# Convolution inputs transposed by VectorE in blocks, the first FFN low half moved ahead of a weight split, and SSD sums fetched in parts

## The chip, the cores and the metric

One core of one Trainium2 chip runs the whole program. The metric is device time in microseconds of one execution, lower is better. TensorE is called PE, VectorE DVE, ScalarE ACT, GpSimd POOL and SyncE SP, as in the profile.

## The reference, cut to what matters

Two stacks of two layers each run over one sequence of 256 tokens with 1024 channels in float32. Each layer is a gated FFN (`f1`), a mixer (`m`) and a second FFN (`f2`). The mixer of the second stack has three branches: an SSD (state space) branch, a retention branch and an attention branch. The part that the change touches is the SSD branch and every FFN:

```python
def ssd_mixer(z, xbc, dt_raw, conv_w, conv_b, dt_bias, a_log, d_skip, norm_g):
    xbc = jax.nn.silu(causal_dwconv(xbc, conv_w, conv_b))     # 4 taps along the tokens, 1536 channels
    xs, bm, cm = jnp.split(xbc, [1024, 1280], axis=-1)
    ...
    da = jnp.moveaxis(dt * a, 2, -1)
    a_cs = jnp.cumsum(da, axis=-1)                             # the "sums", 16 heads, 2 chunks of 128
    seg = a_cs[..., :, None] - a_cs[..., None, :]
    lmat = jnp.exp(jnp.where(causal, seg, -jnp.inf))
    cb = jnp.einsum('bclgn,bcsgn->bcgls', cm, bm)
    y_diag = jnp.einsum('bcgjls,bcsgjp->bclgjp', cb[:, :, :, None] * lmat, xdt)
    ...
def swiglu(u, w1, w3, w2):
    return (jax.nn.silu(u @ w1) * (u @ w3)) @ w2               # 2816 hidden channels
```

## The kernel before, in words

Every weight matrix comes from DRAM in units of 128 x 2048 float32 (1 MB), queued by SP in a fixed order into five slots `raw`. For each unit ACT writes a rounded high half `w_hi` (four slots) and DVE writes the remainder `w_lo` in place of `raw`. PE then does three matmuls for each product (high by high, high by low, low by high), all through the helper at L684. One unit is 24 matmuls of 512 columns: 4 row tiles of the weights, 2 halves `r` of the tokens, 3 products. The semaphore `unit_used` gives a unit's slots back to ACT and SP. Each engine runs its own list of work, written out by hand, strictly in order; `through(u)` in a mixer's list splits all units up to `u` of that mixer.

**FFN.** Eleven steps of 256 hidden channels. A step has two gate/up units (into PSUM `work`) and one down unit (into PSUM `acc`). `hidden` multiplies silu(gate) by up. `turn_blocks` (L1880) transposes the 256 x 256 product with 16 DVE block transposes of 32 partitions x 128 elements. `hidden_halves` writes the high half `yt_hi` (ACT, L1370) and the low half `yt_lo` (DVE, L1870) of the result, and PE's down matmuls wait for the latter. In step 0, both ACT and DVE split units `u+4` and `u+5` before `hidden_halves(0)`; in every later step one unit is split ahead of it. Unit `u+4` holds the down weights of step 0, `u+5` the gate/up weights of step 2.

**The second stack's mixer.** 56 units. Those that matter here are 30 to 35 (projection `xbc`, three chunks of 512 channels), 36 to 39 (`br_a`, the attention branch's output, two chunks), 40 to 43 (`z`, two chunks), 44 to 47 (`gate_s`). PSUM `acc` is used in two pairs of banks. `br_a` chunk 0 and `z` chunk 0 use pair 0, `br_a` chunk 1 and `z` chunk 1 use pair 1; PE may write a pair again only when DVE has read it (`gated`). The `xbc` chunks are copied by ACT from PSUM to `S["rows"]` with tokens on partitions. The convolution wants channels on partitions: PE transposes 24 tiles (`turn_xbc`, L691) into six `work` banks, ACT takes each bank twice (`take_xbc`: one scaled copy for each of two tiles into `S["conv"]`, L1621, and a plain copy into `S["padded"]`, L1622), and DVE adds three shifted taps (`convolve`, 12 instructions for four tiles, L2230). `conv_silu` (ACT, L1648) follows for each group of four tiles, and PE turns groups 0 and 1 back (`turn_xs`, L1149) between units of `z`. DVE's order there is: `through(40)`, `convolve(0)`, `through(41)`, `gated` of `br_a` 0, `mix_a(0)`, `convolve(1)`, `gated` of `br_a` 1, `through(42)`, `convolve(2)`, `through(43)`, `mix_a(1)`, `through(44)`, `rows_xs(0)`, `through(45)`, `rows_xs(1)`, the `cb` masks, `through(46)`, `scaled` (L2334), and then the weights of the 16 heads (`weights`, L2303). PE's matmuls `carried` (L1170), after unit 44, wait for `scaled`.

The cumulative sums (16 KB) are stored to DRAM by ACT's queue and read back, spread over all partitions, into `after` with four DMAs of 512 KB (L1640). `after` lies on `yt_hi` and `yt_lo`, so the DMAs wait until `br_a` is done. POOL subtracts each row's start and clips at zero (L660, two instructions for a head), ACT takes the exponential for each head (`decays`, L1667) and DVE multiplies by `cb` (`weights`). Six head slots `seg` are reused, so an exponential for head `hd` waits for PE's head `hd - 6`.

## Time and profile before

| | us |
|---|---|
| median of 3 runs | 2473.92 |
| lowest, highest | 2473.02, 2474.35 |
| profiled execution: its own time | 2475.39 |
| profiled execution: span of the trace | 2473.6 |
| PE busy | 2449.8 |
| DVE busy | 1848.1 |
| ACT busy | 1277.1 |
| POOL busy | 146.3 |

The span is the time from the first to the last instruction in the trace; the profiled execution's own time is 1.8 us longer. "Idle before" is the time that an engine stood still ahead of an instruction, with the engine and tile that ended the wait behind an arrow. Matmuls overlap on PE: one is shown as 390 ns long, but the next one starts 0.23 us after it. Tiles of the mixers all lie in one tensor, `field`.

### The profile page before, as it was taken

How to read it: one execution, taken by the hardware profiler on the slowest of the kernel's cores; microseconds unless marked ns; L12 is line 12 of the kernel's file. 1: busy time of each engine (PE TensorE's matmuls, PEld its weight loads, DVE VectorE, ACT ScalarE, POOL GpSimd, SP SyncE). 2: the span in 40 equal slices, each digit the busy share in tenths (PEclk: the TensorE clock that was granted, in tenths of full speed). 3: DMA queues.
4: the chain of work that ended last, by engine and by line, in shares of the span. 5: the costliest groups of instructions: out<-in, count | busy, mean ns of one | idle time of the engine just before them, and what ended most of it. 6: DMA issues, size and time to landing. Idle time of an engine off the chain costs nothing.

```text
span 2473.6 us, 30287 instructions
## 1 busy us (share of the span) xinstructions
PE 2449.8 (99%) x11626; PEld 2030.0 (82%) x11626; DVE 1848.1 (75%) x2898; ACT 1277.1 (52%) x1695; POOL 146.3 (6%) x160
## 2 busy tenths in 40 slices
PE   9999999999999999999999999999999999999999
PEld 7888888888888888788888888788888888888887
DVE  7775678778856788788657678878877657597876
ACT  5445654454457544544566655544544567564543
POOL 0000000000000000000100032000000100050000
PEclk9999999999999999999999999999999999999999
DMA  7775456555654566566654554665666644555563
GB/s 248 217 253 172 154 175 197 189 188 188 231 185 146 178 188 200 196 224 200 207 167 147 177 193 151 191 192 187 198 195 201 208 152 151 180 191 162 190 197 123
DMA packets 311390, 463.31 MB, mean 187 GB/s; under 512 B 18432, under 2 KB 208208, under 8 KB 310992
## 3 DMA queue, kind: packets, MB, share of 16 engines
q1 hardware_dynamic: 307280, 452.90, 56.5%
q10 hardware_dynamic: 3968, 8.49, 1.1%
q8 instruction: 93, 1.52, 0.2%
q14 instruction: 49, 0.40, 0.1%
HBM read 457.10 MB, written 4.23 MB: 187 GB/s over the span
## 4 chain that ended last, share of the span: by engine, by line
PE 91%; DVE 4%; ACT 2%; DMA 1%; issue 1%; SPq 0%; DVEq 0%; ACTq 0%
PE acc L684 52%; PE work L684 33%; DVE w_lo L1720 2%; DVE field L1880 2%; PE work L691 1%; DMA raw<-w_in_dram 1%; ACT w_hi L1229 1%; PE work L891 1%; PE acc L925 1%; PE work L909 1%; ACT xt_hi L1293 1%; PE work L719 0%; ACT field L1260 0%; PE acc L1182 0%; PE acc L1181 0%
## 5 line engine op out<-in xcount | busy, mean ns | idle before, releaser
L1720 DVE TENSOR_TENSOR w_lo<-raw,w_hi 128x2048 fp32r<-128x2048 f32 (+1 forms) x416 | 946.5, 2280 | 354.1 <-ACT w_hi L1229 350.7
L1229 ACT CAST w_hi<-raw 128x2048 fp32r<-128x2048 f32 (+1 forms) x416 | 789.7, 1904 | 320.7 <-PE acc L684 108.6
L684 PE MATMUL work<-w_hi,xt_hi 128*128 128x512 f32 x1408 | 549.4, 390 | 3.3 <-DVE xt_lo L1751 3.2
L684 PE MATMUL work<-w_hi,xt_lo 128*128 128x512 f32 x1408 | 548.5, 390 | 0.0
L684 PE MATMUL work<-w_lo,xt_hi 128*128 128x512 f32 x1408 | 548.4, 389 | 0.0
L684 PE MATMUL acc<-w_hi,yt_hi 128*128 128x512 f32 x1088 | 429.0, 394 | 9.5 <-DVE yt_lo L1870 9.5
L684 PE MATMUL acc<-w_hi,yt_lo 128*128 128x512 f32 x1088 | 424.0, 390 | 0.0
L684 PE MATMUL acc<-w_lo,yt_hi 128*128 128x512 f32 x1088 | 423.5, 389 | 0.0
L1880 DVE STREAM_TRANSPOSE field<-field 32x128 f32<-32x128 f32 x1280 | 387.4, 303 | 19.1
L684 PE MATMUL acc<-w_hi,xt_hi 128*128 128x512 f32 (+2 forms) x864 | 336.7, 390 | 0.0
L684 PE MATMUL acc<-w_hi,xt_lo 128*128 128x512 f32 (+2 forms) x864 | 330.6, 383 | 0.0
L684 PE MATMUL acc<-w_lo,xt_hi 128*128 128x512 f32 (+2 forms) x864 | 330.2, 382 | 0.0
L684 PEld LDWEIGHTS work<-w_hi,xt_hi 128*128 128x128 f32 x1408 | 264.7, 188 | 60.0 <-DVE w_lo L1727 2.9
L684 PEld LDWEIGHTS work<-w_hi,xt_lo 128*128 128x128 f32 x1408 | 264.6, 188 | 55.2
L684 PEld LDWEIGHTS work<-w_lo,xt_hi 128*128 128x128 f32 x1408 | 264.6, 188 | 54.3
L684 PEld LDWEIGHTS acc<-w_hi,yt_hi 128*128 128x128 f32 x1088 | 204.3, 188 | 55.0 <-issue 14.2
L684 PEld LDWEIGHTS acc<-w_hi,yt_lo 128*128 128x128 f32 x1088 | 204.2, 188 | 43.3
L684 PEld LDWEIGHTS acc<-w_lo,yt_hi 128*128 128x128 f32 x1088 | 204.5, 188 | 40.7
L1370 ACT CAST yt_hi<-field 128x512 fp32r<-128x512 f32 x80 | 49.7, 622 | 315.3 <-DVE field L1880 315.3
L1301 ACT ACTIVATE field<-work,rs 128x256 f32<-128x256 f32 x176 | 83.5, 475 | 222.4 <-PE work L684 222.1
L684 PEld LDWEIGHTS acc<-w_hi,xt_hi 128*128 128x128 f32 x864 | 162.7, 188 | 32.5 <-issue 2.7
L684 PEld LDWEIGHTS acc<-w_hi,xt_lo 128*128 128x128 f32 x864 | 162.5, 188 | 32.3
(181 smaller groups left out, 1676.1 us busy)
## 6 DMA issues: line engine op xcount, KB each, us to landing
raw<-ffn_w_dram SPq DMA_DIRECT2D x262, 512.0 KB, 4.5
raw<-w_in_dram SPq DMA_DIRECT2D x208, 512.0 KB, 4.5
raw<-w_ffn_in_dram SPq DMA_DIRECT2D x176, 512.0 KB, 4.7
raw<-w_ffn_out_dram SPq DMA_DIRECT2D x88, 512.0 KB, 4.4
raw<-w_branch_dram SPq DMA_DIRECT2D x48, 512.0 KB, 4.4
raw<-w_out_dram SPq DMA_DIRECT2D x32, 512.0 KB, 4.2
bias<-b_gate_dram SPq DMA_DIRECT2D x10, 512.0 KB, 6.8
raw<-w_branch_pool_dram SPq DMA_DIRECT2D x8, 512.0 KB, 4.2
```

What stands on the lines that cost most here:

```text
L684: last = nc.tensor.matmul(out, x[:, kt, k], y, start=start and n == 0, stop=stop and n == 2)
L691: last = nc.tensor.transpose(work[bank][:, (2 * t + r) * P:(2 * t + r + 1) * P], src[:, r, c + t * P:c + (t + 1) * P], ident[:, :])
L891: last = nc.tensor.matmul(banks[s][0][:, j * 256:j * 256 + cols], q(i + j)[half_rows, r * P:(r + 1) * P], k(i + j)[half_rows, 0:cols], sta ...
L909: last = nc.tensor.transpose(bank[:, (s * nk + kt) * P:(s * nk + kt + 1) * P], e(g, r, hp)[:, s, kt * P:(kt + 1) * P], ident[:, :])
L925: last = nc.tensor.matmul(acc[2 * pair + i // 2][64 * s:64 * s + 64, j * 256 + r * P:j * 256 + (r + 1) * P], v[:, kt, kv(i) * 64:kv(i) * 6 ...
L1229: nc.scalar.copy(w_hi[:, slot, 0:n], raw[:, at, 0:n]).then_inc(hi_split[slot], 1)
L1293: last = nc.scalar.activation(xt_hi[:, kt, r * P:(r + 1) * P], banks[pair][:, t * P:(t + 1) * P], ACT.Copy, scale=vec[:, g + kt:g + kt + 1])
L1301: nc.scalar.activation(act_gate[:, r, :], work[2 + r][:, 0:NARROW], ACT.Silu, scale=rs[:, r:r + 1]).then_inc(silu_ready, 1)
L1370: nc.scalar.copy(yt_hi[:, k:k + 2, :], hid_t).then_inc(hidden_hi, 1)
L1720: nc.vector.tensor_tensor(w_lo[:, at, 0:n], raw[:, at, 0:n], w_hi[:, slot, 0:n].bitcast(F32), ALU.subtract).then_inc(unit_split[slot], 1)
L1880: last = nc.vector.transpose(dst[:, :, :, 32 * i:32 * i + 32], src[:, :, :, 32 * o:32 * o + 32])
```

## The change

- **Convolution inputs.** PE's 24 transposes and the six `work` banks go. A new DVE `turn_xbc(c)` transposes one chunk of 512 channels from `S["rows"]` straight into `S["padded"]`, with 16 block transposes of 32 partitions x 256 elements. `turn_xbc(0)` stands ahead of the splits of units 36 to 39, `turn_xbc(1)` behind `through(40)` and ahead of `convolve(0)`, `turn_xbc(2)` ahead of `convolve(1)`. ACT's `take_xbc(c)` now reads four tiles of `padded` into `S["conv"]`, and the six plain copies go. `take_xbc(2)` stands ahead of ACT's split of unit 43.
- **FFN, step 0.** On ACT and on DVE `hidden_halves(0)` now comes before the split of `u+5`.
- **Sums.** The four spreading DMAs are issued one at a time between other work of ACT; `conv_silu(1)` moves up. POOL uses one subtraction for a head and no longer clips. ACT clips with a Relu of the negated value and then takes the exponential, in six groups of heads (3, 3, 3, 3, 2, 2), two instructions for a group.

```diff
-     ("acs", 1), ("xbcT", 6), ("xsT", 4), ("cb", 2), ("mid", 2), ("turn_s", 4), ("turn_y", 4)],
+     ("acs", 1), ("xsT", 4), ("cb", 2), ("mid", 2), ("turn_s", 4), ("turn_y", 4)],
...
+HEADS = (0, 3, 6, 9, 12, 14, 16)
...
-                                for r in range(2):
-                                    last = nc.gpsimd.tensor_scalar(after[:, hd, r, :], after[:, hd, r, :],
-                                                                   starts[:, r, hd:hd + 1], 0.0, ALU.subtract, ALU.min)
-                                last.then_inc(after_ready, 1)
+                                nc.gpsimd.tensor_tensor(after[:, hd, :, :], after[:, hd, :, :],
+                                                        starts[:, :, hd:hd + 1].broadcast_to([P, 2, P]), ALU.subtract) \
...
-                def turn_xbc(pairs):
-                    for i in pairs:
-                        bank, n = count("work", 1, l, "xbcT", i)
-                        pe.wait_ge(work_read[bank], n)
-                        transposes(bank, S["rows"], 2 * i * P).then_inc(work_filled[bank], 1)
...
-                pair, n = chunk_count(1, l, "xbc", 2)
-                pe.wait_ge(chunk_read[pair], n)
-                turn_xbc(range(4))
                 pair, n = chunk_count(1, l, "pv1")
                 pe.wait_ge(chunk_read[pair], n)
                 both("br_a", 0, 1, 36, yt)
-                turn_xbc((4, 5))
                 chunk("br_a", 1, 38, yt)
                 chunk("z", 0, 40)
...
                 split(u + 4)
-                split(u + 5)
                 for j in range(steps - 2):
                     hidden_halves(j)
-                    if j:
-                        split(u + 5 + 3 * j)
+                    split(u + 5 + 3 * j)
                     if j == 2 and stage == 0:
...
-                def take_xbc(i):
-                    bank, n = count("work", 1, l, "xbcT", i)
-                    act.wait_ge(work_filled[bank], n)
-                    for t in range(2):
-                        w = vec[:, 88 + 2 * i + t:89 + 2 * i + t]
-                        nc.scalar.activation(S["conv"](2 * i + t), work[bank][:, t * 256:(t + 1) * 256], ACT.Copy, scale=w)
-                    nc.scalar.copy(S["padded"][:, 2 * i:2 * i + 2, 3:2 * P + 3],
-                                   work[bank][:, :].rearrange("p (t n) -> p t n", t=2)).then_inc(work_read[bank], 1)
-                act.wait_ge(padded_ready, l + 1)
-                for i in range(4):
-                    take_xbc(i)
+                def take_xbc(c):
+                    act.wait_ge(padded_ready, 3 * l + c + 1)
+                    for t in range(4 * c, 4 * c + 4):
+                        last = nc.scalar.activation(S["conv"](t), S["padded"][:, t, 3:2 * P + 3], ACT.Copy,
+                                                    scale=vec[:, 88 + t:89 + t])
+                    last.then_inc(conv_begun, 1)
+                take_xbc(0)
                 through(41)
                 act.wait_ge(sums_ready, l + 1)
                 act.wait_ge(blk_loaded, 48 * depth + 96)
                 act.dma_start(bass.AP(a["scratch"].tensor, 0, [[2 * P, 16], [1, 2 * P]]), sums) \
                     .then_inc(sums_stored, 16)
-                for i in range(4, 6):
-                    take_xbc(i)
+                take_xbc(1)
+                through(42)
+                take_xbc(2)
                 through(43)
                 act.wait_ge(sums_stored, 16 * (l + 1))
                 slot, n = used_count(m + 39)
                 act.wait_ge(unit_used[slot], n)
-                for i in range(4):
+                def spread_sums(i):
                     act.dma_start(after[:, 4 * i:4 * i + 4, :, :],
                                   bass.AP(a["scratch"].tensor, 8 * P * i, [[0, P], [2 * P, 4], [P, 2], [1, P]])) \
                         .then_inc(sums_loaded[i], 16)
+                spread_sums(0)
...
                 conv_silu(0)
+                spread_sums(1)
+                conv_silu(1)
                 through(44)
+                spread_sums(2)
                 rows("z", 0, 41, S["z"], ACT.Silu)
                 through(45)
-                conv_silu(1)
+                spread_sums(3)
+                conv_silu(2)
                 through(46)
-                conv_silu(2)
                 rows("z", 1, 43, S["z"], ACT.Silu)
-                def decays(hds):
-                    for hd in hds:
-                        act.wait_ge(after_ready, l * 16 + (hd + 1))
-                        if hd >= 6:
-                            act.wait_ge(y_done, l * 16 + (hd - 5))
-                        w = S["seg"][:, hd % 6, :].rearrange("p (r q) -> p r q", r=2)
-                        nc.scalar.activation(w, after[:, hd, :, :], ACT.Exp).then_inc(decay_ready, 1)
+                def decays(i):
+                    first, end = HEADS[i], HEADS[i + 1]
+                    act.wait_ge(after_ready, l * 16 + end)
+                    x = after[:, first:end, :, :].rearrange("p h r q -> p (h r q)")
+                    nc.scalar.activation(x, x, ACT.Relu, scale=-1.0).then_inc(exponents_bounded, 1)
+                    act.wait_ge(exponents_bounded, (len(HEADS) - 1) * l + i + 1)
+                    if end > 6:
+                        act.wait_ge(y_done, l * 16 + (end - 6))
+                    w = S["seg"][:, first % 6:first % 6 + end - first, :].rearrange("p h q -> p (h q)")
+                    nc.scalar.activation(w, x, ACT.Exp, scale=-1.0).then_inc(decay_ready, 1)
...
-                decays(range(0, 3))
+                decays(0)
                 through(47)
-                decays(range(3, 6))
-                decays(range(6, 9))
+                decays(1)
+                decays(2)
                 through(48)
-                decays(range(9, 12))
-                decays(range(12, 14))
+                decays(3)
+                decays(4)
                 through(49)
                 gate(1, l, "gate_s", 0, S["gate"][:, :, 0:512], 8)
-                decays(range(14, 16))
+                decays(5)
...
                 split(u + 4)
-                split(u + 5)
                 for j in range(steps - 2):
                     hidden_halves(j)
-                    if j:
-                        split(u + 5 + 3 * j)
+                    split(u + 5 + 3 * j)
                     if j == 2 and stage == 0:
...
+                def turn_xbc(c):
+                    pair, n = chunk_count(1, l, "xbc", c)
+                    dve.wait_ge(chunk_read[pair], n)
+                    for i in range(4):
+                        src = S["rows"][32 * i:32 * i + 32, :, c * 512:(c + 1) * 512].rearrange("p r (t n) -> p t r n", t=4)
+                        for o in range(4):
+                            dst = S["padded"][32 * o:32 * o + 32, 4 * c:4 * c + 4, 3:2 * P + 3] \
+                                .rearrange("p t (r n) -> p t r n", r=2)
+                            last = nc.vector.transpose(dst[:, :, :, 32 * i:32 * i + 32], src[:, :, :, 32 * o:32 * o + 32])
+                    last.then_inc(padded_ready, 1)
...
+                turn_xbc(0)
                 through(39)
...
-                    for i in (2 * g, 2 * g + 1):
-                        bank, n = count("work", 1, l, "xbcT", i)
-                        dve.wait_ge(work_read[bank], n + 1)
+                    dve.wait_ge(conv_begun, 3 * l + g + 1)
...
+                turn_xbc(1)
                 convolve(0)
                 through(41)
                 gated(1, l, "br_a", 0, m + 37, B["gate"], 6)
                 mix_a(0)
+                turn_xbc(2)
                 convolve(1)
...
-                        dve.wait_ge(decay_ready, l * 16 + (hd + 1))
+                        i = min(i for i in range(len(HEADS) - 1) if hd < HEADS[i + 1])
+                        dve.wait_ge(decay_ready, (len(HEADS) - 1) * l + i + 1)
                         w = S["seg"][:, hd % 6, :]
                         tt(w, w, S["cb"][:, hd // 8, 0:2 * P], ALU.mult).then_inc(seg_ready, 1)
```

## Rows read from the trace of the kernel before

**Rows 1.** The page: busy time of the engines, share of the span, instructions

```profile
PE 2449.8 (99%) x11626; PEld 2030.0 (82%) x11626; DVE 1848.1 (75%) x2898; ACT 1277.1 (52%) x1695; POOL 146.3 (6%) x160
```

**Rows 2.** Waits of PE: us in total, times, longest

```profile
PE acc L684 <- DVE yt_lo L1870: 9.5, 8, 1.7
...
PE work L1149 <- ACT field L1648: 3.0, 2, 1.9
```

**Rows 3.** PE and DVE, timeline: start us, us, engine, line; first FFN step

```profile
1585.17 0.39 PE L684 MATMUL work<-w_hi,xt_lo 128*128 128x512 f32 x1
1587.25 0.47 PE L684 MATMUL acc<-w_hi,yt_hi 128*128 128x512 f32 x1 [1.69 <-DVE yt_lo L1870]
1587.56 0.40 PE L684 MATMUL acc<-w_lo,yt_hi 128*128 128x512 f32 x1
...
1576.93 5.05 DVE L1880 STREAM_TRANSPOSE field<-field 32x128 f32<-32x128 f32 x16
1582.01 4.50 DVE L1720 TENSOR_TENSOR w_lo<-raw,w_hi 128x2048 fp32r<-128x2048 f32 x2
1586.42 0.68 DVE L1870 TENSOR_TENSOR yt_lo<-field,yt_hi 128x512 fp32r<-128x512 f32 x1
```

**Rows 4.** ACT's timeline of the same step

```profile
1582.01 0.62 ACT L1370 CAST yt_hi<-field 128x512 fp32r<-128x512 f32 x1 [2.52 <-DVE field L1880]
1582.54 1.91 ACT L1229 CAST w_hi<-raw 128x2048 fp32r<-128x2048 f32 x1
1584.36 0.46 ACT L1301 ACTIVATE field<-work,rs 128x256 f32<-128x256 f32 x1
```

**Rows 5.** PE's timeline around the transposes of the convolution's inputs

```profile
1435.71 1.91 PE L691 MATMUL work<-ident,field 128*128 128x128 f32 x16
1437.38 0.48 PE L684 MATMUL acc<-w_hi,yt_hi 128*128 128x512 f32 x1
...
1442.92 1.04 PE L691 MATMUL work<-ident,field 128*128 128x128 f32 x8
```

**Rows 6.** Groups by line: count, busy us, mean ns, idle before, releaser

```profile
L1720 DVE TENSOR_TENSOR w_lo<-raw,w_hi 128x2048 fp32r<-128x2048 f32 (+1 forms) x416 | 946.5, 2280 | 354.1 <-ACT w_hi L1229 350.7
...
L1880 DVE STREAM_TRANSPOSE field<-field 32x128 f32<-32x128 f32 x1280 | 387.4, 303 | 19.1
...
L2230 DVE SCALAR_TENSOR_TENSOR field<-field,vec 128x256 f32<-128x256 f32 x72 | 30.2, 481 | 0.7
...
L2334 DVE TENSOR_TENSOR field<-field,sm 128x1024 f32<-128x1024 f32 x2 | 2.4, 1214 | 0.0
```

**Rows 7.** Windows: stretch, length, busy us of each engine, PEclk, DMA share, GB/s

```profile
1440.41:1488.03 47.62, 45.71 (x209) 37.95 (x208) 40.08 (x62) 29.92 (x44) 26.61 (x24) 0.96 0.59 205
2165.10:2210.34 45.24, 44.15 (x209) 36.62 (x208) 40.07 (x62) 29.98 (x44) 23.88 (x21) 1.00 0.61 210
1472.00:1476.00 4.00, 2.09 (x10) 2.00 (x10) 3.68 (x4) 4.00 (x7) 4.00 (x4) 0.76 0.70 222
```

**Rows 8.** DVE's timeline in that stage, first layer

```profile
1415.91 2.28 DVE L1720 TENSOR_TENSOR w_lo<-raw,w_hi 128x2048 fp32r<-128x2048 f32 x1
...
1437.97 2.29 DVE L1720 TENSOR_TENSOR w_lo<-raw,w_hi 128x2048 fp32r<-128x2048 f32 x1 [3.72 <-ACT w_hi L1229]
...
1486.89 1.22 DVE L2334 TENSOR_TENSOR field<-field,sm 128x1024 f32<-128x1024 f32 x1
```

**Rows 9.** PE's waits and the matmuls behind `scaled`, timeline

```profile
1474.00 1.92 PE L1149 MATMUL work<-ident,field 128*128 128x128 f32 x8 [1.91 <-ACT field L1648]
...
1488.85 1.88 PE L1170 MATMUL work<-field 128*128 128x512 f32 x4
...
2197.88 1.09 PE L1149 MATMUL work<-ident,field 128*128 128x128 f32 x8 [1.09 <-ACT field L1648]
```

**Rows 10.** ACT's timeline: the spreading DMAs, the late unit, the last exponentials

```profile
1455.05 2.02 ACTq L1640 DMA_DIRECT2D after<-scratch_dram  x4
...
1465.96 1.91 ACT L1229 CAST w_hi<-raw 128x2048 fp32r<-128x2048 f32 x1 [5.85 <-DMA raw<-w_in_dram]
...
1503.32 0.86 ACT L1667 ACTIVATE field<-after 128x256 f32<-128x256 f32 x2
```

**Rows 11.** POOL's timeline in the same stage

```profile
1461.42 37.50 POOL L660 TENSOR_SCALAR after<-after,sm 128x128 f32<-128x128 f32 x32 [86.93 <-DMA after<-scratch_dram]
```

**Rows 12.** Line L660 of POOL: count, ns min/median/max, first and last start

```profile
L660 POOL TENSOR_SCALAR after<-after,sm x64: 703/712/3776, 1461.4 to 2222.8; 128x128 f32<-128x128 f32 x64
```

More of the change, by code:

```diff
@@ L262, in build @@
         chunk_read = [sem(f"chunk_read{i}") for i in range(2)]
-        act_step = sem("act_step")
+        exponents_bounded = sem("exponents_bounded")
         dve_step = sem("dve_step")
@@ L284, in build @@
         padded_ready = sem("padded_ready")
+        conv_begun = sem("conv_begun")
         conv_ready = sem("conv_ready")
@@ L658, in _ @@
                                     pool.wait_ge(sums_loaded[hd // 4], 16 * (l + 1))
-                                for r in range(2):
-                                    last = nc.gpsimd.tensor_scalar(after[:, hd, r, :], after[:, hd, r, :],
-                                                                   starts[:, r, hd:hd + 1], 0.0, ALU.subtract, ALU.min)
-                                last.then_inc(after_ready, 1)
+                                nc.gpsimd.tensor_tensor(after[:, hd, :, :], after[:, hd, :, :],
+                                                        starts[:, :, hd:hd + 1].broadcast_to([P, 2, P]), ALU.subtract) \
+                                    .then_inc(after_ready, 1)
                             pool.wait_ge(mean_ready, mean_count(1, l, "s"))
@@ L2184, in mixer2 @@
                 through(33)
-                nc.vector.memset(S["padded"][:, :, 0:3], 0.0).then_inc(padded_ready, 1)
+                nc.vector.memset(S["padded"][:, :, 0:3], 0.0)
                 through(35)
+                def turn_xbc(c):
[8 more added lines that the diff above has]
+                    last.then_inc(padded_ready, 1)
                 dve.wait_ge(dt_exp_ready, l + 1)
```

## The prediction

> **What bounds the kernel now.** I read the busy times first: PE works 2449.8 of 2473.6 us, 99%, DVE 75%, ACT 52% [rows 1]. So time comes only from PE work taken out, or from PE's waits, and a longer list on another engine costs nothing until it becomes later than PE. Then PE's waits, longest first [rows 2]: eight waits for `yt_lo` (9.5 us together, once in each FFN) and two for `conv_silu` ahead of `turn_xs`. The change works on both places, and it takes PE work out in the `xbc` stage. There I read DVE's windows and timeline, since that is the engine that gets the work.
>
> **FFN, step 0.** In the step shown DVE ends its transposes at 1582.0, splits two units until 1586.4, and writes `yt_lo` until 1587.1; PE could have begun its down matmuls at 1585.4 (one step of 0.23 after 1585.17) and begins at 1587.25 [rows 3]. With one split (2.2 us) ahead, `yt_lo` starts at 1584.2 and ends at 1584.9. Its high half is there from 1582.6 [rows 4]. That is ahead of PE, so the whole wait goes. What is late next: on ACT the split of `u+5` now starts where it did before, 1582.5, but ahead of it stood nothing else, so `u+6` and the two silus come 1.9 us later, at 1584.4 and 1586.3 [rows 4]. DVE takes its two splits from 1584.9 to 1589.3, the same end as before (1589.2 in the trace), so the next step's hidden values are not later, and PE needs them only after 5.4 us of down matmuls. The split of `u+5` is done at 1587.1, needed at 1590.8. No later wait is made, and the FFN shows no other wait that could take the time back. Gain: the eight reported waits are 9.5 us [rows 2]. The report leaves out that a matmul normally overlaps its predecessor: start to start it is 2.08 instead of 0.23 us, and the next interval 0.31 [rows 3], so a wait of 1.69 costs 1.93. I take 0.25 more for each of the eight: 9.5 + 2.0 = **11.5 us gained**.
>
> **PE's transposes.** Sixteen take 1437.38 - 1435.71 = 1.67 us [rows 5], 0.104 each; 24 take 2.5 us in a layer, 5.0 in both. PE gets them back if it stays the bound there.
>
> **DVE's new work.** 48 block transposes of 32 x 256 in each layer. The trace has only 32 x 128, at 303 ns, sixteen in 5.05 us, so start to start 0.316 [rows 3, 6]. Bounds for twice the elements: 303 ns if the size costs nothing (16 x 0.316 = 5.1 us for a chunk), double if all of it is size (10.1 us). Which is nearer: DVE's float32 instructions take 1214 ns for 1024 elements and 2280 for 2048 [rows 6], a slope of 1.04 ns. 128 more elements at that slope are 133 ns: 437 ns, with the 13 ns between two of them 0.45, times 16 = **7.25 us for a chunk**, 21.7 for a layer. The Trainium skill (Vector Engine (DVE) Microarchitecture Reference, section 3.8) says that the transposer sustains one element per cycle and lane, so by its rule the slope is the same; were the array filled and drained anew for each block, the cost would be nearer the double. No row here decides that.
>
> **Where these lie.** `turn_xbc(0)` begins at 1415.9. The low half of unit 36 then ends at 1425.4 instead of 1418.1, while PE starts that unit 24 matmuls before 1435.71, at 1430.2 [rows 5, 8]: hidden, and DVE has caught up by unit 39. `turn_xbc(1)` is put behind the split of unit 40, which ends at 1440.2 [rows 8] and waits for PE to release a slot. DVE's idle 3.7 us before that split stays unused. From there to the end of `scaled` before: 47.6 us, of which DVE is busy 40.1 in the first layer, 45.2 with 40.1 in the second [rows 7]. So 7.5 and 5.2 us are idle, and 14.5 us (two chunks) come in. DVE is in order, and PE's `carried` matmuls start when `scaled` ends (1488.0 against 1488.85 [rows 8, 9]). What PE alone would need: the first window is 2.4 us longer than the second, whose wait of 1.09 [rows 9] costs about 1.4 with its lost overlap, so the first layer loses 3.8 at `turn_xs`; 1488.85 less that and less 2.5 of transposes is 1482.5. DVE ends at 1488.0 + 14.5 - 7.5, plus some 0.2 that isn't usable, less 0.2 for the earlier start = 1495.0. **DVE becomes the bound**, by 12.5 us over what PE alone would need. In place of 2.5 us saved and the waits of rows 9 recovered, the first layer loses 7.0. The second, with 5.2 idle, loses 9.3. Together **16.3 us lost**.
>
> On the way the waits show at other places. PE reaches `z` chunk 0 at 1452.0 (four units of 5.45 after 1430.2), but its PSUM pair is released by `gated` of `br_a` 0, now behind 7.25 + 5.0 (`convolve`, 12 x 0.42 [rows 6]) + 2.2 + 0.7: 1455.3, a wait of 3.3. `take_xbc(2)` on ACT waits for `turn_xbc(2)`, which ends at about 1464.4, and behind it are queued the split of unit 43, the first spreading DMA and `conv_silu(0)`, some 7 us in all. PE's `turn_xs(0)`, which is due at 1466.3 even after the first wait, waits until 1471. These waits aren't added: they lie inside the 12.5 us.
>
> The clock: after the wait of 1.91 at 1474.00 [rows 9] the granted clock over 1472 to 1476 is 0.76 of 2.4 GHz, which is half of that stretch, all from 1474 on, at 1.2 GHz; in the second layer, after a wait of 1.09, the window shows 1.00 [rows 7]. The new waits are above 1.9, so PE will be at 1.2 GHz again for some microseconds, perhaps three times in a layer. As PE has some 2.5 us in hand before `carried`, I count nothing.
>
> **ACT and the sums.** Six plain copies go; 12 exponentials and Relus take the place of 16 exponentials. Clipping adds a pass over 4096 elements, but ACT has room. The exponentials of heads 12 and 13 now run as one and delay the split of unit 49, which DVE awaits: 0.2 in a layer, 0.4. The first spreading DMA starts at about 1468 instead of 1455.05 [rows 10], lands 6 later, and POOL's 16 instructions must be done before the last exponentials, at 1503.3 before [rows 10] and 1510 now. That leaves 36 us for 16 heads, 2.25 each. POOL before: 37.5 us for 32 instructions, 2.34 for a head [rows 11], though one alone takes 0.70, up to 3.8 where it stands behind DVE [rows 12]. One instruction of 256 elements isn't in the trace: between 1.4 us (twice 0.70) and 3.8 (the longest). I take 1.8, under the 2.34, as half as many instructions can be held up: hidden, with 7 us to spare at the end. The late unit 44 (5.85 us for its DMA behind the four spreads [rows 10]) no longer matters.
>
> **The sum.** -11.5 + 16.3 + 0.4 = +5.2 us on the profiled execution's own 2475.39 (span 2473.6 and 1.8 around it), 2480.6. The median is 1.5 lower than that execution: 2473.9 + 5.1 = **2479.0**.
>
> **Rivals.**
> - *Cheap transposes, faster.* If 32 x 256 takes hardly more than 303 ns, a chunk is 5.1 us. Each us off a chunk is worth 4 us (two exposed chunks, two layers): 5.2 - 4 x 2.15 = -3.4, 2470.5. Break-even is at 5.95 us a chunk, 359 ns each. For it: the fixed part of a transpose isn't known, and at 303 ns for 128 elements much of it must be fixed. Against: the slope in rows 6. To be faster by more than 5 us a chunk would have to be under 4.65 us, or DVE's list shorter elsewhere too.
> - *DVE isn't the bound, faster.* The transposes fit into its idle time and PE sets the pace: -11.5 - 5.0 - 5.2 (the waits at `turn_xs`, 3.8 and 1.4) = -21.7, 2452.2. This decides only if a chunk takes under 1 us on the path: DVE without it would end at 1480.7, PE at 1482.5. The Trainium skill (VectorE: DVE Perf Modes, Rules for kernel authors) speaks against it: it sends a 128 x 128 transpose to TensorE and only 32 x 32 ones to VectorE. For it only the 75% share, an average; in the windows of rows 7 DVE is busy 84 and 89% already.
> - *POOL is late.* It decides from 2.25 us a head. At 2.5 us the last exponentials wait until 1474 + 40 = 1514, 4 us in each layer: +8, 2487. At 3.0 it is 12 in each: 2503.
> - *Transposes cost double.* 10.1 us a chunk: 5.2 + 4 x 2.85 = +16.6, 2490.5.
> - *The FFN edit gives nothing*, since the next stall takes its place: +16.7, 2490.6. Against: no later wait found.
>
> **How the numbers follow.** DVE-bound with about 7.25 us a chunk 0.54 (its own range, 6.4 to 8 us a chunk, 2475.6 to 2482); cheap transposes 0.15, a third of it with DVE's list shorter elsewhere too; no bound by DVE 0.07; POOL late 0.11; double cost 0.08; FFN 0.05. The range of 8 in 10 leaves out the free swap, at 0.07, and the far end of POOL: 2470 to 2490. A measurement of this kernel can tell about 0.2%, 5 us, from no change. Slower by more are half of the likeliest case and the last three, 0.51; within it, 2469 to 2478.9, are the other half and most of the cheap case, 0.37; faster 0.12.
>
> **What would show it.** Eight `yt_lo` waits gone; a transposing instruction of 32 x 256 near 437 ns; DVE without a gap from the split of unit 40 to `scaled`, 54 to 55 us; a new PE wait at unit 40 for `gated`, one for `conv_silu(0)` and one at `carried` for `scaled`, and a PEclk below 1 there. It is wrong if a chunk takes far from 7.25 us, if POOL ends after the last `seg` slot is free, or if PE shows no waits in the stage.

## The result and the profile after

The changed kernel takes **2489.15 us** (median of 4 runs, 2488.50 to 2489.98), the kernel before in the same comparison 2473.47 (4 runs, 2472.43 to 2474.35). The ratio is 1.0064, with a 95% interval of 1.0046 to 1.0081: slower by 15.7 us. The forecast was 5.1 us slower, with a range of 2470 to 2490. So the direction is right, and the size is three times too small. The profiled execution took 2489.98 itself, its span is 2488.2 (before 2473.6), so the two traces differ by 14.6 us.

The page of the kernel after, busy time of the engines, against [rows 1]:

```profile
PE 2451.6 (99%) x11578; PEld 2030.0 (82%) x11578; DVE 1896.0 (76%) x2994; ACT 1274.6 (51%) x1675; POOL 107.4 (4%) x128
```

PE has 48 instructions fewer and is busy 1.8 us longer; DVE has 96 more and is busy 47.9 us longer. The 96 are the transposes, and they are 41.8 of it (below). The other 6 us are instructions that were there before and now take longer. That is the first sign of what the forecast lacked.

The waits of PE after, against [rows 2] (us in total, times, longest):

```profile
PE acc L685 <- DVE field L1983: 6.3, 2, 3.1
PE acc L685 <- DVE w_lo L1714: 5.8, 4, 2.8
PE work L1139 <- ACT field L1636: 5.6, 2, 2.8
PE work L1160 <- DVE field L2340: 5.2, 2, 2.6
```

All eight waits for `yt_lo` are gone. In their place stand three that were forecast: for `gated` (L1983) at unit 40, for `conv_silu` (L1636), for `scaled` (L2340) ahead of `carried`, each once in a layer. The fourth, for low halves that DVE writes late, was not named apart.

The groups of DVE by line, against [rows 6]:

```profile
L2189 DVE STREAM_TRANSPOSE field<-field 32x256 f32<-32x256 f32 x96 | 41.8, 436 | 1.2
L2233 DVE SCALAR_TENSOR_TENSOR field<-field,vec 128x256 f32<-128x256 f32 x72 | 36.3, 565 | 0.6
```

A transpose of 32 x 256 takes 436 ns (forecast 437). The convolution's taps, the same 72 instructions as before, went from 481 ns mean and 30.2 us busy to 565 and 36.3.

The two windows of the stage, from the end of the split of unit 40 to the end of `scaled`, in the first and the second layer, and two shorter ones inside and behind the first (columns as in [rows 7]):

```profile
1433.33:1492.08 58.75, 48.12 (x197) 38.22 (x196) 57.96 (x94) 30.36 (x39) 17.68 (x16) 0.91 0.50 167
2166.82:2226.01 59.19, 46.74 (x197) 37.17 (x196) 58.40 (x94) 30.36 (x39) 18.04 (x16) 0.94 0.49 166
1448.00:1452.00 4.00, 3.51 (x8) 2.80 (x9) 3.85 (x7) 0.00 (x0) 0.00 (x0) 0.57 0.45 172
1492.00:1496.00 4.00, 3.79 (x9) 2.02 (x10) 4.00 (x8) 0.00 (x0) 0.00 (x0) 0.61 0.50 192
```

In both layers DVE is busy 99% of the stretch: it is the bound, as forecast. But the stretch is 58.75 and 59.19 us long, not the 54 to 55 forecast. Before it was 47.62 and 45.24 [rows 7], so the layers lose 11.1 and 13.95 us here.

Where the rest of the time goes is read from four instants of each trace: the starts of the memset of `padded` and of `scaled`, in the first and the second layer. The stretches between them, in us, for this comparison and for the experiments below:

| | to memset 1 | memset 1 to `scaled` | on to memset 2 | memset 2 to `scaled` | to the end | span |
|---|---|---|---|---|---|---|
| before | 1402.2 | 84.7 | 640.0 | 82.3 | 264.4 | 2473.6 |
| after | 1395.3 | 95.6 | 637.9 | 96.1 | 263.3 | 2488.2 |
| 1, FFN's order alone | 1395.3 | 82.8 | 637.0 | 82.3 | 262.4 | 2459.8 |
| 2, transposes alone | 1401.6 | 92.0 | 640.0 | 92.1 | 264.5 | 2490.2 |
| 3, after with POOL's old form | 1395.0 | 92.2 | 637.0 | 92.3 | 263.2 | 2479.7 |
| 4, after with PE's transposes | 1395.6 | 80.9 | 636.8 | 81.0 | 262.3 | 2456.6 |
| 6, second chunk earlier | 1395.2 | 92.8 | 637.8 | 92.8 | 261.8 | 2480.4 |
| 8, two chunks on DVE | 1394.6 | 79.6 | 636.9 | 79.7 | 262.1 | 2452.9 |
| 10, transposes and spreading | 1402.1 | 92.0 | 640.7 | 92.0 | 266.9 | 2493.7 |

After against before: -6.9 in the first column, in which five of the eight FFNs lie, +10.9 and +13.8 in the two stages, -2.1 and -1.1 in the two with the other three FFNs. So the whole loss is in the two stages that the forecast named.

DVE's timeline shows where the 4 us over the forecast lie, first layer:

```profile
1433.33 7.18 DVE L2189 STREAM_TRANSPOSE field<-field 32x256 f32<-32x256 f32 x16
1440.54 5.09 DVE L2233 SCALAR_TENSOR_TENSOR field<-field,vec 128x256 f32<-128x256 f32 x12
...
1463.69 2.46 DVE L1714 TENSOR_TENSOR w_lo<-raw,w_hi 128x2048 fp32r<-128x2048 f32 x1
1466.08 7.89 DVE L2233 SCALAR_TENSOR_TENSOR field<-field,vec 128x256 f32<-128x256 f32 x12
1473.89 2.70 DVE L1714 TENSOR_TENSOR w_lo<-raw,w_hi 128x2048 fp32r<-128x2048 f32 x1
1476.52 1.63 DVE L2246 TENSOR_TENSOR field<-field 128x1024 f32<-128x1024 f32 x1
1478.07 2.71 DVE L1714 TENSOR_TENSOR w_lo<-raw,w_hi 128x2048 fp32r<-128x2048 f32 x1
1480.70 0.68 DVE L2270 TENSOR_TENSOR field<-work,sm 128x512 f32<-128x512 f32 x1
...
1490.95 1.21 DVE L2340 TENSOR_TENSOR field<-field,sm 128x1024 f32<-128x1024 f32 x1
```

and POOL's timeline in the same stretch:

```profile
1462.82 4.56 POOL L661 TENSOR_TENSOR after<-after,sm 128x256 f32<-128x256 f32 x4 [95.18 <-DMA after<-scratch_dram]
1469.29 13.11 POOL L661 TENSOR_TENSOR after<-after,sm 128x256 f32<-128x256 f32 x12 [1.91 <-DMA after<-scratch_dram]
```

The first convolution takes 5.09 us, the third, of the same 12 instructions, 7.89. A split takes 2.70 instead of 2.28, `mix_a` 1.63 instead of 1.21. All of these run while POOL does the new subtraction (1462.8 to 1467.4 and 1469.3 to 1482.4), the third convolution but for its part in POOL's gap of 1.9 us. The instructions of L2270, which read PSUM, take 0.68 both beside POOL and, at 1485.3 and later, without it.

Added up, the first layer's DVE instructions in this stretch are lengthened by 2.80 (third convolution), 0.18, 0.42 and 0.43 (three splits) and 0.42 (`mix_a`), 4.25 us together; the same five in the second layer by 4.7. The forecast's stretches, 47.62 + 7.0 and 45.24 + 9.3, with these on top are 58.9 and 59.2 us, against 58.75 and 59.19 measured. Nothing else of size is missing from them.

### The profile page after: what moved, and what is told of

Same layout as the page of the kernel before. It is cut to its first block and busy times, and to the rows that moved or that the text cites. A ratio compares the mean times of both kernels' runs of the same rounds, so it can differ in the third digit from the quotient of the medians.

```text
span 2488.2 us, 30213 instructions
## 1 busy us (share of the span) xinstructions
PE 2451.6 (99%) x11578; PEld 2030.0 (82%) x11578; DVE 1896.0 (76%) x2994; ACT 1274.6 (51%) x1675; POOL 107.4 (4%) x128
## 5 line engine op out<-in xcount | busy, mean ns | idle before, releaser
L685 PEld LDWEIGHTS work<-w_lo,xt_hi 128*128 128x128 f32 x1408 | 264.4, 188 | 54.3
L1291 ACT ACTIVATE field<-work,rs 128x256 f32<-128x256 f32 x176 | 82.8, 474 | 208.7 <-PE work L685 208.3
```

The lines of the kernel that those rows point to most:

```text
L685: last = nc.tensor.matmul(out, x[:, kt, k], y, start=start and n == 0, stop=stop and n == 2)
L1291: nc.scalar.activation(act_gate[:, r, :], work[2 + r][:, 0:NARROW], ACT.Silu, scale=rs[:, r:r + 1]).then_inc(silu_ready, 1)
```

## The experiments

Before was run beside each group: 2473.21 us (the first four kernels), 2472.99 (the next four), 2473.49 (the last three).

**1. The FFN's order alone.** The kernel before with this, on DVE and the same on ACT:

```diff
                 split(u + 4)
-                split(u + 5)
                 for j in range(steps - 2):
                     hidden_halves(j)
-                    if j:
-                        split(u + 5 + 3 * j)
+                    split(u + 5 + 3 * j)
```

> The kernel before with the FFN edit alone. Both theories: the eight waits for yt_lo go and nothing takes their place, 11.5 us less than before, 2462. A rival that a later wait gives it back would show 2468 or more.

Measured: 2462.15 us, ratio 0.9956 (0.9944 to 0.9969), 11.1 us faster. The step was sized rightly: the gain is above the 9.5 us of the waits alone, as it has to be if a wait also costs a matmul's overlap. The rival that the next stall takes its place falls.

**2. The transposes alone, on DVE.** The kernel before with the new `turn_xbc` and `take_xbc` at their places; FFN order, spreading DMAs, POOL and exponentials stay old.

```diff
-                turn_xbc(range(4))          # PE
-                turn_xbc((4, 5))
...
+                turn_xbc(0)                 # DVE, ahead of through(39)
...
+                turn_xbc(1)
                 convolve(0)
...
                 mix_a(0)
+                turn_xbc(2)
                 convolve(1)
```

> The kernel before with the transposes on DVE alone: no FFN edit, POOL, ACT's exponentials and the four spreading DMAs as before. Theory A: 16 us more than before, 2490. Theory B says the same here, as POOL's instructions are the old ones; the sum of this and the others would then miss the changed kernel's time by 8 us.

Measured: 2492.47 us, ratio 1.0078 (1.0065 to 1.0090), 19.3 us slower, where the forecast had 16.3 for this part. Its waits of PE:

```profile
PE acc L686 <- DVE yt_lo L1858: 9.5, 8, 1.7
PE acc L686 <- DVE field L1979: 6.3, 2, 3.1
PE work L1140 <- ACT field L1636: 5.9, 2, 3.1
PE work L1161 <- DVE field L2335: 2.8, 2, 1.8
```

and ACT's timeline among the last exponentials:

```profile
1510.40 0.40 ACT L1655 ACTIVATE field<-after 128x256 f32<-128x256 f32 x1
1512.91 0.42 ACT L1655 ACTIVATE field<-after 128x256 f32<-128x256 f32 x1 [2.10 <-POOL after L662]
```

The waits for `gated`, `conv_silu` and `scaled` are all here, so they come from the transposes and from nothing else. From the memset to `scaled` it is 92.0 and 92.1 us, in the table above, against 84.7 and 82.3: 17.1 together, near the 16.3 forecast, and the two traces differ by 16.6. The medians differ by 19.3. The gap is in the trace of before: its first stage has 84.7, while experiment 1, with the same instructions there, has 82.8, and both have 82.3 in the second. Before's profiled execution was 2.2 us above the median of this group, 2473.21. With 82.3 for both layers the transposes cost 9.7 and 9.8, near the 19.3 of the medians. The traces show where the 1.9 us between 84.7 and 82.8 come from: before, PE waits 1.91 for `conv_silu` and the granted clock over 1460 to 1480 is 0.91; in experiment 1 it waits 1.6 and the clock over the same stretch is 1.00.

POOL's 32 old subtractions start at 1470.2 instead of 1461.4 [rows 11] and last 42.7 us, so ACT waits for them four times, 5.0 us together. That is the picture of the rival of a late POOL, but the stretches behind `scaled` are 640.0 and 264.5, as before: what ACT waits there costs nothing that can be seen.

**3. The change with POOL's old form of instruction.** The clipping stays on ACT as in the change.

```diff
-    nc.gpsimd.tensor_tensor(after[:, hd, :, :], after[:, hd, :, :],
-                            starts[:, :, hd:hd + 1].broadcast_to([P, 2, P]), ALU.subtract)
+    for r in range(2):
+        last = nc.gpsimd.tensor_scalar(after[:, hd, r, :], after[:, hd, r, :],
+                                       starts[:, r, hd:hd + 1], None, ALU.subtract)
```

> The changed kernel, with POOL's subtraction turned back into two instructions with a per-partition scalar for each head (the clipping stays on ACT). Theory A, DVE's list is longer and each of its instructions takes as long as before: no change, 2489 (within 2). Theory B, POOL's two-input subtraction slows the DVE instructions that run beside it, 4.2 us in each layer: 8.4 less, 2481, and the third convolve takes 5.0 us instead of 7.9.

Measured: 2481.47 us, ratio 1.0038 (1.0025 to 1.0050): 8.3 us slower than before, and 7.7 faster than the change. Its five runs lie further apart than those of the other kernels, 2479.55 to 2486.11, so the medians alone fix the 7.7 only to a few us; the trace below is the better measure. DVE's timeline:

```profile
1465.55 5.46 DVE L2234 SCALAR_TENSOR_TENSOR field<-field,vec 128x256 f32<-128x256 f32 x12
1470.94 2.37 DVE L1715 TENSOR_TENSOR w_lo<-raw,w_hi 128x2048 fp32r<-128x2048 f32 x1
1473.24 1.21 DVE L2247 TENSOR_TENSOR field<-field 128x1024 f32<-128x1024 f32 x1
...
1487.24 1.21 DVE L2341 TENSOR_TENSOR field<-field,sm 128x1024 f32<-128x1024 f32 x1
```

and POOL's:

```profile
1462.50 36.34 POOL L662 TENSOR_SCALAR after<-after,sm 128x128 f32<-128x128 f32 x32 [95.19 <-DMA after<-scratch_dram]
```

POOL now works twice as long, over the same DVE instructions and beyond, and they are hardly slowed: 5.46 instead of 7.89, 2.37 instead of 2.70, 1.21 instead of 1.63. From the start of the third convolution to the start of `scaled` it is 21.69 us here and 1490.95 - 1466.08 = 24.87 in the change. So 3.2 us of the first layer lie here, and from the memset to `scaled` it is 3.4 and 3.8 in the two layers: together 7.2, the price of POOL's new instruction over its old one, paid by DVE. Nearly all of the 7.7 us is in it. The old form isn't free either: the convolution is 0.37 and the four splits together 0.5 us longer than where POOL is idle, 0.9 against the change's 4.25.

**4. The change with PE's transposes kept**, so that DVE has no new work.

```diff
-     ("acs", 1), ("xsT", 4), ...
+     ("acs", 1), ("xbcT", 6), ("xsT", 4), ...
...
+                turn_xbc(range(4))          # PE, as before; take_xbc as before
...
-                turn_xbc(0)                 # DVE; (1) and (2) likewise
```

> The changed kernel with the transposes left on PE as before: the FFN edit and the sums' part alone. Theory A: 11.5 less from the FFN and up to 5.2 less as conv_silu is no longer late, 2457. Theory B: the same, or up to 4 us more, 2457 to 2461, as POOL slows DVE here too, but DVE has idle time. If the transposes on DVE weren't the loss, this kernel would be above 2473.

Measured: 2458.05 us, ratio 0.9938 (0.9925 to 0.9952), 15.2 faster than before, and 4.1 faster than experiment 1. In the table the two stages are 80.9 and 81.0 us, 3.2 under experiment 1's. DVE's timeline in it:

```profile
1451.94 7.12 DVE L2235 SCALAR_TENSOR_TENSOR field<-field,vec 128x256 f32<-128x256 f32 x12
1458.98 2.70 DVE L1727 TENSOR_TENSOR w_lo<-raw,w_hi 128x2048 fp32r<-128x2048 f32 x1
1461.60 1.63 DVE L2248 TENSOR_TENSOR field<-field 128x1024 f32<-128x1024 f32 x1
```

The same DVE instructions are slowed here too, and PE shows no wait in the stage. So here the slowing seems to cost nothing, as DVE isn't the bound; experiment 5 tests that.

**5. The same with POOL's old form**, to price the slowing where DVE isn't the bound; the edit is that of experiment 3 on the kernel of experiment 4.

> Transposes left on PE, the FFN edit and the sums' part, with POOL's two instructions with a per-partition scalar. Theory B says that the two-input subtraction slows DVE's third convolve from 5.1 to 7.1 us there too, but DVE has idle time left ahead of scaled, so taking it back changes nothing: 2458. If the slowed DVE costs wherever it happens: 2450 to 2454.

Measured: 2458.24 us, ratio 0.9938 (0.9926 to 0.9951): 0.2 from experiment 4, nothing that can be told. Its third convolution takes 5.25 us instead of 7.12, and the time stays. So the slowing costs only where DVE is the bound.

**6. The second chunk turned earlier.** The change, with `turn_xbc(1)` ahead of the split of unit 40, in DVE's idle 3.72 us that the forecast called unused.

```diff
+                turn_xbc(1)
                 through(40)
...
-                turn_xbc(1)
                 convolve(0)
```

> The changed kernel with turn_xbc(1) moved ahead of DVE's through(40), into the 3.7 us in which DVE waits there. Theory A (and B): in a stage bound by DVE's list each idle us that is filled comes off the time, 3.7 in each layer: 7.4 less than the changed kernel's 2489.2, 2481.8. If the place in the list doesn't matter: 2489.

Measured: 2481.98 us, ratio 1.0032 (1.0019 to 1.0044), 7.2 faster than the change. Its waits of PE:

```profile
PE work L1139 <- ACT field L1636: 8.3, 2, 4.2
PE acc L685 <- DVE w_lo L1714: 6.1, 4, 1.9
...
PE work L1160 <- DVE field L2340: 2.7, 2, 2.1
```

The wait for `gated` is gone and the one for `scaled` has halved, while the one for `conv_silu` has grown from 5.6 to 8.3. Twice 3.7 us of idle time filled on DVE gives 7.2 us of the end, as it must if DVE's list is the bound. The table shows it less evenly: 2.8 and 3.3 us in the two stages and 1.5 in the last stretch, where the granted clock behind `scaled` is 1.00 over 10 us and in the change 0.83. The 3.7 don't come off in full because POOL costs DVE more here. DVE's second and third convolution, and POOL:

```profile
1453.63 6.17 DVE L2234 SCALAR_TENSOR_TENSOR field<-field,vec 128x256 f32<-128x256 f32 x12
...
1463.12 9.16 DVE L2234 SCALAR_TENSOR_TENSOR field<-field,vec 128x256 f32<-128x256 f32 x12
```

```profile
1457.20 3.07 POOL L661 TENSOR_TENSOR after<-after,sm 128x256 f32<-128x256 f32 x4 [89.73 <-DMA after<-scratch_dram]
1462.84 9.16 POOL L661 TENSOR_TENSOR after<-after,sm 128x256 f32<-128x256 f32 x12 [2.56 <-DMA after<-scratch_dram]
```

All sixteen subtractions of a layer now run beside convolution instructions, the last twelve one for one with them, and lengthen them by 1.08 + 4.07 = 5.15 us. In the change four of the sixteen run beside instructions that read PSUM and aren't lengthened, and the sum was 4.25. The difference of 0.9 is what is missing in the first layer: 95.6 - 3.7 + 0.9 = 92.8. In the second it is 0.4, and 96.1 - 3.7 + 0.4 = 92.8.

**7. One chunk on DVE.** The kernel of experiment 4 with chunk 0 turned by DVE ahead of units 36 to 39, PE turning 16 tiles instead of 24.

```diff
-                turn_xbc(range(4))          # PE
+                turn_xbc((2, 3))
...
+                turn_xbc(0)                 # DVE
                 through(39)
```

> FFN edit, sums' part, and only the first chunk transposed by DVE (where DVE has idle time ahead of unit 39); PE keeps 16 of the 24 transposes. Theory A: DVE's chunk is free there and PE saves 8 x 0.104 us in each layer: 1.7 less than the same kernel with all 24 on PE (2458.1), 2456.4. If DVE transposes cost wherever they stand: 2470.

Measured: 2456.93 us, ratio 0.9932 (0.9920 to 0.9945), 1.1 below experiment 4, where 1.7 were expected. A DVE transpose at this place costs nothing on the path.

**8. Two chunks on DVE**, the second behind the split of unit 37, PE turning 8 tiles, and POOL's old form with the clipping on ACT.

```diff
                 turn_xbc(0)
+                through(37)
+                turn_xbc(1)
                 through(39)
```

> The same with the first two chunks on DVE, the second one behind the split of unit 37, and POOL's per-partition scalar form. PE keeps 8 transposes. Theory A: 14.5 us go into 12.2 idle, 1.9 are left over and come out of DVE's distance to PE at scaled, which is about 1.8: 3.3 less than 2458.1, 2454.8. If the left-over counts in full: 2458.6.

Measured: **2455.36 us**, ratio 0.9927 (0.9913 to 0.9940), the fastest of all: 17.6 under the kernel before and 34 under the change. What is left of PE's waits from 1 us up:

```profile
PE work L686 <- DVE xt_lo L1768: 3.9, 4, 1.7
PE acc L795 <- DVE heat L1721: 1.4, 1, 1.4
PE work L721 <- DVE w_lo L1744: 1.3, 1, 1.3
```

None of them lies in the stage. From experiment 4 on, each chunk that DVE takes over is worth some 1.1 to 1.6 us; eight transposes on PE are 8 x 0.104 = 0.83 in a layer, 1.67 in both. PE's gain is as the forecast costed it, as long as DVE has room. Single steps of this size are at the edge of what these runs can tell.

**9. The spreading alone.** Experiment 1 with the DMAs one at a time and `conv_silu(1)` and `(2)` moved up; POOL and exponentials old.

```diff
+                spread_sums(0)
                 conv_silu(0)
+                spread_sums(1)
+                conv_silu(1)
                 through(44)
+                spread_sums(2)
                 rows("z", 0, 41, S["z"], ACT.Silu)
                 through(45)
-                conv_silu(1)
-                through(46)
+                spread_sums(3)
                 conv_silu(2)
+                through(46)
```

> The kernel before with the FFN edit and with the four spreading DMAs issued one at a time and conv_silu(1) and (2) moved up; POOL and ACT's exponentials as before. If the gain of the sums' part (4.1 us, 2462.2 to 2458.1) comes from the transfers and the order alone: 2458. If it needs the new POOL and ACT instructions: 2462.

Measured: 2458.54 us, ratio 0.9941 (0.9928 to 0.9955), 3.6 under experiment 1. So of the 4.1 us that the sums' part gives in experiment 4 nearly all comes from this order and not from POOL's or ACT's new instructions. Whether the single DMAs or the earlier `conv_silu` do it was not taken apart. The forecast had these microseconds in its profile, as the waits of [rows 9], 3.8 and 1.4 with their cost. It booked them only under the rival in which DVE isn't the bound.

**10. The transposes with the spreading**, on experiment 2.

> The kernel with the transposes on DVE alone (2492.5), and in addition the DMAs issued one at a time. In that kernel's trace ACT waits for POOL ahead of two of the last exponentials, 0.4 and 2.1 us. If the DMAs all at once make POOL late, this is 1 to 2.5 us faster, 2490 to 2491.5; if POOL is late because it starts late and is slow beside a busy DVE, no change, 2492.5.

Measured: 2493.33 us (4 runs, 2492.16 to 2495.49), ratio 1.0082 (1.0068 to 1.0096): no gain over experiment 2's 2492.47. ACT has no wait for POOL left among the exponentials, and the stages are 92.0 us as in experiment 2 (its last stretch is longer, 266.9 us: there the granted clock is 0.66 over the 10 us behind `scaled`, in experiment 2 it is 1.00). So the late POOL of experiment 2 was no part of its loss, and the same edit that is worth 3.6 us when PE is the bound is worth nothing here.

**11. Two chunks and the spreading**, with POOL's and ACT's instructions all old; the edits of experiments 8 and 9 without the new exponentials.

> FFN edit, DMAs one at a time, two chunks on DVE, and POOL and the exponentials as in the kernel before. By theories A and B the form of POOL's work is worth nothing where DVE isn't the bound: 2455.4, as with the scalar form and the Relu.

Measured: 2455.94 us, ratio 0.9930 (0.9917 to 0.9942): level with experiment 8. The new form of the sums isn't needed for the best time.

## Why the prediction was right in direction and short in size

- **FFN, step 0.** Forecast -11.5, measured -11.1. Right, and so is the reason: no later wait came.
- **Price of a block transpose.** Forecast 437 ns and 7.25 us a chunk, measured 436 and 7.18. The Trainium skill (Vector Engine (DVE) Microarchitecture Reference, section 3.8) says that the transposer sustains one element per cycle and lane. The trace agrees as far as it goes: 128 more elements took 133 ns more, the slope of 1.04 ns that DVE's other float32 instructions have. The rivals of cheap transposes and of double cost fall.
- **DVE becomes the bound.** Right: 99% busy, the forecast waits at the forecast places, and experiments 2 and 6 show it from both sides. The part forecast at +16.3 is 16.6 between the traces and 19.3 between the medians. The 7.5 us of DVE's idle time in the first layer hold some 2 that the usual execution doesn't seem to have (experiment 2; read from two traces, not tested). The forecast took the profiled execution's distance from the median, 1.5, off at the end, as if it stayed; it lay in idle time that DVE's longer list fills, and was gone.
- **ACT and the sums: the term that is missing.** The forecast has "hidden, with 7 us to spare at the end" and adds 0.4 us. For POOL's own length it holds: 35.7 us for 32 instructions, 1.1 each where 1.8 was taken, done by 1482.4, far ahead of the last exponentials. What the sum puts at nothing, without a reason, is what POOL's new instruction does to DVE. The sum took all of DVE's durations from before and added the transposes, in a stretch where every microsecond of DVE counts. Experiment 3 puts 7.7 us on that term, its trace 7.2. The step costed one engine's instruction by that engine alone. Its own rows had a hint: it read that a POOL instruction takes 0.70 us alone and up to 3.8 where it stands behind DVE [rows 12], and asked what that does to POOL, not what it does to DVE.
- **The clock.** Forecast below 1 behind the new waits and worth nothing. It is 0.57 over 1448 to 1452 and 0.61 over 1492 to 1496, above. A drop ahead of `scaled` costs nothing that shows, as DVE sets the end of `scaled`. A drop behind it does: there the stretches are 0.9 us longer than experiment 1's in each layer (637.9 against 637.0, 263.3 against 262.4). The grouped exponentials, forecast at 0.2 a layer, aren't the cause: experiment 3 has them in both layers, but the drop behind `scaled` in the second alone, and its stretches are 637.0 and 263.2; experiment 4 has them without any drop, and 636.8 and 262.3. Experiment 3's windows of 10 us from there (columns as in [rows 7]):

```profile
1487.00:1497.00 10.00, 8.49 (x46) 6.82 (x47) 9.93 (x14) 5.22 (x7) 10.00 (x8) 1.00 0.33 107
2216.50:2226.50 10.00, 8.73 (x41) 6.43 (x41) 9.57 (x14) 3.39 (x3) 10.00 (x9) 0.83 0.29 103
```

- **POOL late.** It fell: in the change POOL is done long before it is needed, and where it was late (experiment 2) the end didn't wait for it.
- **The sum.** FFN -11.1, transposes +19.3, POOL's form +7.7: +15.9, against +15.7 measured. The rest of the sums' part adds nothing where DVE is the bound (experiment 10; and experiment 3's +8.3 is -11.1 + 19.3 = 8.2). Of the 10.6 us by which the forecast was short, POOL's form is 7.7, and the transposes' part 3.0, about 2 of it the profiled execution's own. These sums are of medians from different comparisons, good to a microsecond or two, so that they close to 0.2 is in part luck.

The measured 2489.15 lies 0.85 us inside the forecast's range, and that is luck. The upper end was kept for a late POOL, which didn't come; a term that the sum lacks filled the room. The range was also drawn too narrow for its own rivals: double cost (2490.5) and an FFN edit without effect (2490.6), 0.13 together, lie just outside it, and its text doesn't say so.

The rival in which DVE isn't the bound was priced at 2452.2, with all three chunks on DVE. No run tests it as priced. The kernel that comes nearest to that time is experiment 8, at 2455.36, with the third chunk left on PE: only what fits into DVE's idle time ahead of unit 40 goes to DVE.

## What to carry to other kernels

Moving work from a full engine to one at 75% is decided by the stretch, not by the share: here two chunks fitted into DVE's idle time early in the stage (79.6 us from the memset to `scaled`), and with all three on DVE the stage took 92 to 96. An edit on GpSimd that runs beside a busy VectorE has two prices, its own length and what it adds to VectorE's instructions, and here the second counted only where VectorE was the bound. A change of several parts is worth taking apart: one part gave 11 us, one 4 where PE was the bound, and they were hidden under a third that lost 19 and a new form of one instruction that lost nearly 8.

## What the runs showed of the hardware that was not expected

- **GpSimd's two-input instruction slows VectorE's two-input instructions on SBUF.** Beside it the 12 convolution instructions took 7.89 us instead of 5.09 (8.46 in the second layer), a split of 128 x 2048 took 2.70 instead of 2.28, an addition of 128 x 1024 took 1.63 instead of 1.21. Instructions of VectorE with PSUM as one source took 0.68 with it and without. Beside GpSimd's form with one scalar for each partition the convolution took 5.46 and the split 2.37. The Trainium skill (GPSIMD Engine Reference, section 8, Key points) says that the two engines share their SBUF interfaces and contend when VectorE's instruction has two SBUF inputs; the rows above agree, and add that GpSimd's own form of instruction matters as well.
- **The price goes by GpSimd's instructions, not by VectorE's time.** A split of 2.28 us and an addition of 1.21 us are both lengthened by 0.42, though one is twice as long; in experiment 6 sixteen subtractions lengthen convolution instructions by 5.15 us, 0.32 each. GpSimd pays too, and by VectorE's length: a subtraction takes 0.61 us at the least and 2.66 beside a split. The two look as if they took turns; no run tests that.

```profile
1474.41 2.66 POOL L661 TENSOR_TENSOR after<-after,sm 128x256 f32<-128x256 f32 x1
```

- **TensorE at half clock behind a wait.** The forecast named this, but put its price at nothing. Behind a wait of 3.15 us it ran at 1.2 GHz (granted clock 0.50 from 1448.54 to 1451.95), with a matmul every 0.43 us where 0.23 is usual. Behind a wait of 1.94 us, in the first layer of experiment 3, it did not drop (the 1.00 above). Its timeline in the kernel after:

```profile
1448.49 0.77 PE L685 MATMUL acc<-w_hi,xt_hi 128*128 128x512 f32 x1 [3.15 <-DVE field L1983]
1449.06 0.63 PE L685 MATMUL acc<-w_lo,xt_hi 128*128 128x512 f32 x1
1449.48 0.63 PE L685 MATMUL acc<-w_hi,xt_lo 128*128 128x512 f32 x1
1449.91 0.63 PE L685 MATMUL acc<-w_hi,xt_hi 128*128 128x512 f32 x1
```

A busy PE behind such a wait isn't PE at its pace. That fits PE's busy time, which rose by 1.8 us although 48 instructions went; no run isolates it.
